# Two quarters of four feed-forward runs with a seven-product down projection

### What does this kernel compute?

```python
def swiglu(h, w_gate, w_up, w_down):
    return (jax.nn.silu(h @ w_gate) * (h @ w_up)) @ w_down

for l in range(DEPTH):                      # DEPTH = 2
    h = rms_norm(x, ffn1_norm[l])
    x = x + 0.5 * swiglu(h, ffn1_w_gate[l], ffn1_w_up[l], ffn1_w_down[l])
    h = rms_norm(x, mix_norm[l])
    z = h @ w_in[l]
    ...                                     # sliding-window attention, spatial gating, pooling
    x = x + y @ w_out[l]
    h = rms_norm(x, ffn2_norm[l])
    x = x + 0.5 * swiglu(h, ffn2_w_gate[l], ffn2_w_up[l], ffn2_w_down[l])
return rms_norm(x, final_norm)
```

### What does the change do?

In runs 0, 3, 4 and 7 the quarters become 6, 6, 6 and 4 chunks, and in the second and third of them the down projection on the two tiles of 512 tokens takes two output chunks, two halves of the hidden chunks (3 each) and the two tiles as a 2 by 2 by 2 block product: seven products of three matmuls (m1 to m7) in place of eight. VectorE makes four sums of hidden values once for each such quarter (`dsum`, into the new buffer `DS`) and four sums of weights for each pair of output chunks (`wsum`). ScalarE copies m1 and m6 on to the next bank and m5 to SBUF; GpSimd adds this copy into `X` for the second tile of both output chunks (`adds`), VectorE adds the other parts (`addd`, `addu`). The first gate and up product of the next quarter, which stood ahead of the last two output chunks, comes after them there. The scratch memory for DMA descriptors is set to 4096. In the mixers' norms the root of the leading 256 tokens takes its bias from an input.

```diff
 QUARTERS = [6, 6, 5, 5]
+EVENED = [6, 6, 6, 4]
+DGE = 4096
...
+HEADAT = 8
+FILLAG = 0
+PAIRED = {0: (1, 2), 3: (1, 2), 4: (1, 2), 7: (1, 2)}
+WSUM_ON = ("dve", "dve", "dve", "dve")
...
+            r.paired = PAIRED.get(r.n, ())
+            r.quarters = EVENED if r.paired else QUARTERS
...
-        o = self.op("act", "root", h, t_act(n, 1), [s.op], [bank], table="sqrt")
+        o = self.op("act", "root", h, t_act(n, 1) + (0.25 if self.hides(nm, a0) else 0.0), [s.op], [bank], table="sqrt")
...
+    def hidden_sums(self, run, q, G):
+        s = run.dsums = run.dsums_of[q] = Step("dsum", c=q, gi=G, run=run)
+        s.up = self.db.take(s)
+        s.prevs = {}
+        m = G // 2
+        first = [run.hid[q, j, t].op for j in range(m) for t in range(2)]
+        s.prevs[1, 0] = self.op("dve", "dsum", (s, 1, 0, m), 0.2 + m * 512 / 1920.0, first, [s.up], cls=0)
+        for i0, i1 in ((0, m - 1), (m - 1, m)):
+            n = (i1 - i0) * 512
+            u1, u2 = ([run.hid[q, m + i, t].op for i in range(i0, i1)] for t in range(2))
+            t1 = s.prevs[1, 0]
+            t2 = s.prevs[2, i0] = self.op("dve", "dsum", (s, 2, i0, i1), 0.2 + n / 1920.0, u2 + [t1], [s.up], cls=-1)
+            s.prevs[3, i0] = self.op("dve", "dsum", (s, 3, i0, i1), 0.2 + n / 1920.0, u2 + first, [s.up], cls=-1)
+            s.prevs[4, i0] = self.op("dve", "dsum", (s, 4, i0, i1), 0.2 + n / 1920.0, u1 + [t2], [s.up], cls=-1)
+    def pair_down(self, run, ld, q, G, d):
+        s = Step("pair", d=d, c=q, gi=G, run=run, load=ld)
+        s.P, s.Q, s.R, s.S = (Step(k, d=d, c=q, run=run, load=ld, up=s) for k in ("dp", "dq", "dr", "ds"))
+        before, run.pair = run.pair, s
+        m = G // 2
+        n = m * 128
+        th = run.dsums.up
+        T = {i: [o for (k, i0), o in run.dsums.prevs.items() if k == i] for i in (1, 2, 3, 4)}
+        b11, b21, b22 = ([run.hid[q, j, t].op for j in js] for js, t in ((range(m), 0), (range(m, G), 0), (range(m, G), 1)))
+        sh = self.sb.take(s)
+        def wsum(i, after, holds):
+            e = WSUM_ON[i - 1]
+            return self.op(e, "wsum", (s, i), t_pool(n) if e == "pool" else 0.1 + n / 1920.0, after, holds)
+        s1 = wsum(1, [ld.op], [sh, ld.old])
+        s2 = wsum(2, [s1], [sh, ld.old])
+        s3 = wsum(3, [ld.op], [sh, ld.old])
+        s4 = wsum(4, [s2], [sh, ld.old])
+        more = self.fbank.more
+        P, S, Q, R = self.fbank.take(s.P, True), self.fbank.take(s.S, True), more.take(s.Q), more.take(s.R)
+        Q.added = R.added = True
+        P.behind = S.behind = more.asked - 2
+        x11, x12 = self.x_ops(*run.tiles[0], (d,)), self.x_ops(*run.tiles[1], (d,))
+        x21, x22 = self.x_ops(*run.tiles[0], (d + 1,)), self.x_ops(*run.tiles[1], (d + 1,))
+        m1 = self.op("pe", "m1", s, t_mm(512, m), [ld.op] + b11, [P, ld.old])
+        m5 = self.op("pe", "m5", s, t_mm(512, m), [s1] + T[1], [S, sh, th])
+        cp1 = self.op("act", "cp1", s, t_act(512), [m1], [P, Q], cls=-1)
+        m6 = self.op("pe", "m6", s, t_mm(512, m), [s2, cp1] + T[2], [Q, sh, th])
+        m2 = self.op("pe", "m2", s, t_mm(512, m), [cp1] + b21 + ([before.P.pe_op] if before else []), [P, ld.old])
+        cp2 = self.op("act", "cp2", s, t_act(512), [m6], [Q, R], cls=-1)
+        eb = self.m5.take(s.S)
+        cp5 = self.op("act", "cp5", s, t_act(512), [m5], [S, eb], cls=-1)
+        m7 = self.op("pe", "m7", s, t_mm(512, m), [s3, cp2] + T[3] + ([before.pe_op] if before else []), [R, sh, th])
+        m3 = self.op("pe", "m3", s, t_mm(512, m), [s4, cp2] + b22 + ([before.Q.pe_op] if before else []), [Q, sh])
+        au = self.op("dve", "addu", s, t_dve(512), [m7] + x22, [R], cls=-1)
+        m4 = self.op("pe", "m4", s, t_mm(512, m), T[4] + [au] + ([before.R.pe_op] if before else []), [R, th, ld.old])
+        a11 = self.op("dve", "addd", s.P, t_dve(512), [m2] + x11, [P])
+        a12 = self.op("dve", "addd", s.Q, t_dve(512), [m3] + x12, [Q])
+        a5 = self.op("pool", "adds", (s, 0), t_pool(512), [cp5, a12], [eb])
+        a6 = self.op("pool", "adds", (s, 1), t_pool(512), [cp5, au], [eb])
+        a21 = self.op("dve", "addd", s.R, t_dve(512), [m4] + x21, [R])
+        s.Q.pe_op = m3
+        s.op = m2
+        s.prevs = (sh, P, Q, R, S, eb)
+        self.x_set(*run.tiles[0], d, a11)
+        self.x_set(*run.tiles[1], d, a5)
+        self.x_set(*run.tiles[0], d + 1, a21)
+        self.x_set(*run.tiles[1], d + 1, a6)
+        run.pairs[q, d] = s
+        for t in range(2):
+            for k in range(2):
+                run.downs[q, d + k, t] = ((s.P, s.Q), (s.R, s))[k][t]
+        s.P.pe_op, s.R.pe_op, s.pe_op = m2, m4, m7
+        ld.users.append(s)
...
+            rest = []
             for d in range(8):
                 if part == 1 and q == cut and d == 6:
                     return
...
-    nc = bass.Bass("TRN2", target_bir_lowering=False)
+    nc = bass.Bass("TRN2", target_bir_lowering=False, dynamic_dma_scratch_size=DGE)
...
+        DS = sb("DS", [128, 4, 3, 512], BF16)
...
+            def d1(s):
+                ff_bank(s.P)
+                halves_in(s, 0, 0)
+                q.wait_ge(fw_in[s.load.slot], s.load)
+                product("m1", s, s.P, rawd(s, 0, 0), hid_half(s, 0, 0), True, s.gi // 2)
+
+            def d5(s):
+                ff_bank(s.S)
+                w_ready(s, 1)
+                sums_in(s, 1)
+                product("m5", s, s.S, wdb(s, 1), DS[:, 0, :, :], True, s.gi // 2)
+
+            def d6(s):
+                w_ready(s, 2)
+                sums_in(s, 2)
+                q.wait_ge(m1_copied, s)
+                product("m6", s, s.Q, wdb(s, 2), DS[:, 1, :, :], False, s.gi // 2)
...
+            def d4(s):
+                sums_in(s, 4)
+                q.wait_ge(u_added, s)
+                product("m4", s, s.R, rawd(s, 1, 1), DS[:, 3, :, :], False, s.gi // 2)
...
+        def pair_sum(s, i):
+            return {1: lambda: (rawd(s, 1, 0), rawd(s, 1, 1), ALU.add),
+                    2: lambda: (wdb(s, 1), rawd(s, 0, 0), ALU.subtract),
+                    3: lambda: (rawd(s, 0, 0), rawd(s, 1, 0), ALU.subtract),
+                    4: lambda: (rawd(s, 0, 1), wdb(s, 2), ALU.subtract)}[i]()
...
+            def cp5(s):
+                m5_free(q, s.S.prevs[0])
+                m = s.run.mix
+                if m is not None:
+                    q.wait_ge(pv_mm, m.pv[m.zb1 - 1, 1])
+                q.wait_ge(m_done["m5"], s)
+                e.activation(out=m5b(s), in_=fb(s.S), func=AF.Copy, scale=halfway(s)).then_inc(
+                    m5_copied.sem, m5_copied.tick(s))
...
+            def wsum(s, i):
+                q.wait_ge(fw_in[s.load.slot], s.load)
+                p = s.prev
+                if p is not None:
+                    for k in ("m3", "m5", "m6", "m7"):
+                        q.wait_ge(m_done[k], p)
+                for j in {2: (1,), 4: (2,)}.get(i, ()):
+                    q.wait_ge(w_summed if WSUM_ON[j - 1] == "pool" else wd_summed, (s, j))
+                a, b, op = pair_sum(s, i)
+                e.tensor_tensor(out=wdb(s, i), in0=a, in1=b, op=op).then_inc(wd_summed.sem, wd_summed.tick((s, i)))
+
+            def earlier(s, d, t):
+                r = s.run
+                if s.c > 0:
+                    x_last(q, r.downs[s.c - 1, d, t])
+                else:
+                    x_ready(q, r.norm.source, d, r.tiles[t][1] - 1)
+
+            def addd(x):
+                s = x.up
+                k, t, p = {"dp": (0, 0, "m2"), "dq": (0, 1, "m3"), "dr": (1, 0, "m4")}[x.kind]
+                q.wait_ge(m_done[p], s)
+                earlier(s, s.d + k, t)
+                v = xs(*s.run.tiles[t], s.d + k)
+                e.scalar_tensor_tensor(out=v, in0=tv(fb(x)), scalar=halfway(s), in1=v, op0=ALU.mult, op1=ALU.add).then_inc(
+                    x_added.sem, x_added.tick(x))
+
+            def addu(s):
+                q.wait_ge(m_done["m7"], s)
+                earlier(s, s.d + 1, 1)
+                v = xs(*s.run.tiles[1], s.d + 1)
+                e.scalar_tensor_tensor(out=v, in0=tv(fb(s.R)), scalar=halfway(s), in1=v, op0=ALU.mult, op1=ALU.add).then_inc(
+                    u_added.sem, u_added.tick(s))
...
+            def adds(s, k):
+                q.wait_ge(m5_copied, s)
+                if k == 0:
+                    q.wait_ge(x_added, s.Q)
+                else:
+                    q.wait_ge(u_added, s)
+                v = xs(*s.run.tiles[1], s.d + k)
+                e.tensor_tensor(out=v, in0=v, in1=tv(m5b(s)), op=ALU.add).then_inc(s_added.sem, s_added.tick((s, k)))
```

More of the change, by code:

```diff
@@ L156, with last_pair @@
     hid: dict = dataclasses.field(default_factory=dict)
+    quarters: tuple = ()
+    paired: tuple = ()
+    dsums: typing.Any = None
+    pair: typing.Any = None
+    pairs: dict = dataclasses.field(default_factory=dict)
+    dsums_of: dict = dataclasses.field(default_factory=dict)
     def last_downs(self, q):
         return [self.downs[q - 1, d, t] for d in (6, 7) for t in range(3) if (q - 1, d, t) in self.downs]
```

(181 more changed lines are left out.)

40 lines of the change are left out of this document (24 added, 16 removed).

### Where does the old version spend its time?

One profiled execution on the slowest core, in us unless ns is written; L12 is line 12 of the kernel. 1 busy time (PEld: TensorE's weight loads), 2 busy tenths in 40 slices (PEclk: granted clock), 3 DMA queues, 4 the chain that ended last, 5 costly groups with the idle time before them and its releaser, 6 DMA issues.

```text
span 2298.3 us, 44431 instructions; the slowest of 8 cores (2290.7 to 2298.3 us)
## 1 busy us (share of the span) xinstructions
PE 2234.7 (97%) x13453; PEld 1185.4 (52%) x13453; DVE 1390.4 (60%) x2570; ACT 955.8 (42%) x2066; POOL 1147.3 (50%) x1352
## 2 busy tenths in 40 slices
PE   6999999999999999999999999999999999999997
PEld 3555566565555454455555555554544655444444
DVE  6654566766555657664457445657577476756446
ACT  3332346524346424432234223474244652335234
POOL 2555424656424646655446454336464164367653
PEclk9999999999999999999999999999999999999998
DMA  7654535344544545544444444444445454357544
GB/s 178 119 91 72 81 63 85 64 72 71 87 65 76 80 76 82 79 74 69 78 66 74 75 75 72 71 87 79 78 77 86 69 90 78 55 85 148 90 73 112
DMA packets 112134, 189.84 MB, mean 83 GB/s; under 512 B 44320, under 2 KB 78240, under 8 KB 111520
## 3 DMA queue, kind: packets, MB, share of 16 engines
q0 software_dynamic: 67760, 166.22, 44.8%
q1 hardware_dynamic: 43728, 20.00, 3.6%
q10 hardware_dynamic: 416, 0.79, 0.1%
HBM read 329.83 MB, written 8.39 MB: 147 GB/s over the span
## 4 chain that ended last, share of the span: by engine, by line
PE 88%; DMA 5%; issue 2%; POOL 2%; DVE 1%; ACT 1%; SPq 0%; POOLq 0%; DVEq 0%; ACTq 0%
PE PS L1521 26%; PE PS L1535 25%; PE PS L1479 22%; PE PS L1601 5%; PE PS L1677 5%; DMA s_PTs<-s_Pm 4%; PE PS L1610 2%; PE PS L1499 1%; POOL s_Pm L2450 1%; PE PS L1627 1%; DMA s_X<-xT 1%; DMA s_FW<-wgu 1%; PE PS L1643 0%; SPq L2544 0%; ACT s_Eb L1936 0%
## 5 line engine op out<-in xcount | busy, mean ns | idle before, releaser
L1521 PE MATMUL PS<-s_aT,s_FW 128*128 128x512 bf16 (+3 forms) x3600 | 683.6, 344 | 0.3 <-DVE s_X L2079 0.2
L1479 PE MATMUL PS<-s_H,s_FW 128*128 128x512 bf16 (+2 forms) x3680 | 617.9, 320 | 1.4 <-DMA s_FW<-wgu 1.3
L2079 DVE SCALAR_TENSOR_TENSOR s_X<-PS,s_X 128x512 f32<-128x512 f32 (+3 forms) x656 | 376.2, 596 | 223.7 <-PE PS L1521 219.6
L1521 PEld LDWEIGHTS PS<-s_aT,s_FW 128*128 128x128 bf16 x3600 | 327.0, 98 | 316.8 <-issue 5.2
L1479 PEld LDWEIGHTS PS<-s_H,s_FW 128*128 128x128 bf16 x3680 | 318.3, 98 | 271.0 <-issue 4.6
L2362 POOL TENSOR_TENSOR s_PTs<-s_FW 128x512 bf16<-128x512 bf16 x204 | 230.9, 1150 | 160.9 <-DMA s_FW<-wgu 97.2
L1810 ACT ACTIVATE s_sqb<-s_X 128x768 bf16<-128x768 f32 (+2 forms) x167 | 125.8, 772 | 243.2 <-DVE s_X L2079 111.6
L2302 POOL DMA_DIRECT2D s_FW<-wdn x128 | 94.5, 738 | 248.1 <-PE PS L1535 151.0
L1803 ACT ACTIVATE s_stm<-PS 128x512 f32<-128x512 f32 x204 | 121.7, 597 | 230.3 <-DVE PS L2049 203.0
L1535 PE MATMUL PS<-s_H,s_FW 128*128 128x512 bf16 x816 | 207.9, 379 | 1.3 <-DMA s_FW<-wgu 0.9
L1535 PE MATMUL PS<-s_QT,s_PTs 128*128 128x512 bf16 x816 | 204.5, 379 | 1.3 <-POOL s_PTs L2362 1.1
(11 more groups left out here) (120 smaller groups left out, 2887.8 us busy)
## 6 DMA issues: line engine op xcount, KB each, us to landing
s_FW<-wgu POOLq DMA_DIRECT2D x176, 512.0 KB, 5.7
s_FW<-wdn POOLq DMA_DIRECT2D x64, 384.0 KB, 4.9
s_FW<-wdn POOLq DMA_DIRECT2D x64, 320.0 KB, 4.5
s_MW<-win POOLq DMA_DIRECT2D x24, 512.0 KB, 5.3
s_MW<-wout POOLq DMA_DIRECT2D x16, 512.0 KB, 5.4
out<-s_X SPq DMA_DIRECT2D x6, 768.0 KB, 7.1
s_X<-xT POOLq DMA_DIRECT2D x4, 768.0 KB, 22.5
s_X<-xT POOLq DMA_DIRECT2D x2, 1536.0 KB, 34.5
```

The source lines that it names most:

```text
L1479: ins = e.matmul(fb(s)[:, 0:n], lhsT=FW[:, s.load.slot, o + k * 128:o + (k + 1) * 128], rhs=H[:, k, s.a0 * 128:s.a1 * 128], start=k == 0, ...
L1521: ins = e.matmul(fb(s)[:, 0:n], lhsT=FW[:, s.load.slot, w0 + j * 128:w0 + (j + 1) * 128], rhs=aT[:, j, l0:l0 + n], start=j == 0, stop=j == ...
L2079: e.scalar_tensor_tensor(out=xs(s.a0, s.a1, s.d), in0=tv(fb(s)[:, 0:n]), scalar=0.5 if r.mode_at(s.c) == "silu" else 0.25, in1=xs(s.a0, s. ...
```

### How fast was the old version?

| | before |
|---|---|
| time, median of 3 runs | 2306.76 us (2305.93 to 2312.38) |
| profiled execution, slowest core's span | 2298.3 us |
| spans of the 8 cores | 2290.7 to 2298.3 us |
| TensorE matmul busy | 2234.7 us, 97% |
| VectorE busy | 1390.4 us, 60% |
| ScalarE busy | 955.8 us, 42% |
| GpSimd busy | 1147.3 us, 50% |
| TensorE share of the chain that ended last | 88% |
| granted TensorE clock, mean of each core | 0.994 to 0.997 |

### Faster or slower?

New time over old: 1.011, so slower.

| | before | after |
|---|---|---|
| time, median | 2306.35 us | 2329.55 us |
| ratio after/before, 95% interval | | 1.011 (1.0092 to 1.0128) |
| profiled execution, slowest core's span | 2298.3 us | 2329.0 us |
| TensorE matmul busy | 2234.7 us | 2228.5 us |
| VectorE busy | 1390.4 us | 1486.6 us |

The change made the kernel slower, by 23 us between the medians and by some 25 us by the ratio.

What follows compares the result with a forecast made beforehand. TensorE was taken to bound the kernel where the change acts: 2306.8 us, less 20.7 for fewer matmuls, plus 10 for waits, gives 2296 us. The range was 2283 to 2316 us.

Steps and rivals of the forecast that it cites:

- 96 matmuls fewer are worth 20.7 us: Paired down projections: 32 pairs need 21 matmuls of 512 columns each in place of 24, at 0.216 us, off TensorE.
- In a stretch of plain down projections: Where the change acts, TensorE is busy for all of 26.00 us, VectorE for 15.51 and ScalarE for 3.24.
- A sum of weights takes 0.35 us: VectorE's four sums per pair: 0.35 us for 384 columns, estimated from 1.217 us for a bf16 sum of 2048 columns.
- GpSimd's adds and ScalarE's copies fit into their idle time: Paired quarters: the work added on GpSimd and ScalarE fits their idle time; no time was added for it.
- 10 us of waits, 1.3 us in a quarter: TensorE waits in the 8 quarters, from VectorE's add before the fourth product, banks held and the chain of copies.
- The strongest way to the other side: VectorE's whole excess and a drained chain cost 4 us a quarter, 32 us, giving 2318 us; slower by over 0.3%: 0.20.
- The split 6, 6, 6, 4 leaves the amount: The new quarters move work but leave its amount; no time was added for them.

### Why the prediction failed

The prediction was 2296 us, faster by 0.5%; measured was 2329.6 us, slower by 1.1% (ratio 1.0092 to 1.0128), above its range of 2283 to 2316 us.

The main cause: VectorE's sums of weights, which read two operands from SBUF (the on-chip memory in which weights, hidden values and `X` lie), are held while GpSimd runs its adds, which read SBUF too. One VectorE add lets GpSimd's adds go, and the sums stand next but one behind it in VectorE's own order, so the two meet. Of the four sums for a pair of output chunks, half of the first and third ones (32 of 64 on the slowest core) met such adds; the mean of the 64 rose to 808 ns, while the second and fourth sums of the same size took 350 ns. The VectorE add that the fourth product needs stands behind them, and TensorE waited for it 21.8 us in 14 waits on the slowest core. With the adds left out and GpSimd filling a buffer with zeros for about as long in their place, the sums took 355 ns, these waits were gone, and the kernel took 2298.1 us: 31 us less than with the adds.

The waits had a second price. In six of the eight quarters a wait of 1.1 us was followed by one of 2.1 us, and behind each of these six the granted clock of the slowest core was at the lower of its two levels for some 3.4 us (0.51 in the quarter shown above, which has 1.00 ahead of the wait); over the eight cores this followed 27 of 48 such waits. Six times 3.4 us at about half speed is 10 us by estimate; with the 21.8 us of waits that makes 32 us, about the difference to the kernel with fills. In the kernel before and in the one with fills the clock did not fall in these quarters.

Point by point:

- *96 matmuls fewer are worth 20.7 us, with no gap between short products.* The count and the spacing held. Products of three matmuls follow each other in 0.64 to 0.65 us, and the count fell by 96 and by 16 more of the last quarter.
- *In a stretch of plain down projections (1240 to 1266 us of the kernel before) VectorE is busy for 15.51 of 26.00 us.* This was misread: only the first half is plain, and from 1253 us on gate and up products run in between. In the plain half VectorE is busy for 9.89 of 13.00 us, so it had less room than the forecast took from the row. That is not what cost the time, as the run with fills shows.
- *A sum of weights takes 0.35 us.* Right for a sum alone (348 to 350 ns), and wrong for those that run while GpSimd adds (two in 2.45 us).
- *GpSimd's adds and ScalarE's copies fit into their idle time.* This is the step that failed. The adds do fit into GpSimd's time, but they were priced on GpSimd's account alone, and their main price is on VectorE: the 64 first and third sums took 49.2 us where 64 x 0.35 would be 22.4 us. With the adds cut to 8 columns they took 20.4 us and the kernel 2289.8 and 2292.8 us.
- *10 us of waits, 1.3 us in a quarter.* The waits for the VectorE add in front of the fourth product alone made 21.8 us, 2.7 us in a quarter, and the time without matmuls grew by 36.9 us on the slowest cores' pages. The clock behind the waits was not in the sum at all; the mean of the cores' granted clocks fell from 0.996 to 0.992, about 8 us.
- *The strongest way to the other side: VectorE's excess of work, 2318 us.* The direction was that of the result, and the waits stood in front of the fourth product as said there, but not for that reason: with the same list of work on VectorE, and GpSimd not reading, those waits went away.
- *The split 6, 6, 6, 4 leaves the amount.* The split, the smaller scratch memory and the second root without the seven products measured 1.0028 (1.0014 to 1.0041), about 6 us slower. Which of the three it is stays open. With it the sum nearly closes: 2302 us of the kernel before beside these runs, - 21 + 6, gives 2287 us, where the kernel with the 8-column adds took 2290 and 2293 us. By this difference, an estimate, 3 us are left for other waits, and 7 us in the kernel with fills, which was 7 us faster than the kernel before. So without the hold the forecast of 2296 us would have come out near in part by luck: its 10 us of waits stood in for the 6 us that it had put at nothing.

The hold could be seen in the kernel before. VectorE's sums of 2048 columns there have a median of 1.22 us, and the prediction took its price from a group in which none was held (mean 1217 ns). Two other groups of that shape have means of 1359 and 1450 ns, and in each the longest sum began while GpSimd was adding (start, us, engine, line, operation):

```profile
50.55 1.64 POOL L2382 TENSOR_TENSOR s_accb<-s_accb,s_sqb 128x768 f32<-128x768 f32 x1 [1.14 <-ACT s_sqb L1810]
50.94 2.33 DVE L2032 TENSOR_TENSOR s_QT<-s_H 128x2048 bf16<-128x2048 bf16 x1
...
53.20 1.21 DVE L2039 TENSOR_TENSOR s_GVN<-s_H 128x2048 bf16<-128x2048 bf16 x1
...
53.75 2.16 POOL L2382 TENSOR_TENSOR s_accb<-s_accb,s_sqb 128x768 f32<-128x768 f32 x1
54.33 2.65 DVE L2036 TENSOR_TENSOR s_QT<-s_H,s_QT 128x2048 bf16<-128x2048 bf16 x1
```

They took 2.33 and 2.65 us, and each ended about 1.1 us behind the GpSimd add that it had met. The sum at 53.20, which began first, took its 1.21 us, and here the GpSimd add behind it was the longer one (2.16 us where such adds have a mean of 1.65). So the price of meeting could have been read from the longest instruction of a group; its fastest mean hid it.

When GpSimd's adds were made to wait until VectorE's sums of the pair after next were done, with all work kept, the median was 2314.7 us beside 2305.6 us of the kernel before (ratio 1.0065, 1.0028 to 1.0102, instead of 1.011): the first and third sums fell to a mean of 457 ns and the waits for the add were gone, but the later adds kept a buffer from ScalarE and delayed GpSimd's next sums. Undoing the overlap by a wait gave back about half of the loss, 14 of 23 us by the medians and 10 of 25 us by the ratios.

### What carries over to other kernels?

Before work is moved to an engine with idle time, look at what it reads and which instructions of the other engines will run beside it: here a VectorE instruction with both operands in SBUF and a GpSimd instruction that reads SBUF did not run side by side, and the price appeared on the engine that started second. In the trace this shows as one line of code with two mean durations; compare the same shape with and without the other engine at work. Where a short chain crosses VectorE, put nothing in front of it in VectorE's order that another engine can hold.

### What did the runs show of the hardware?

A bf16 sum of 128x384 with both operands in SBUF took 0.35 us alone, 0.355 us beside GpSimd fills that write SBUF only, and a pair of them took 2.45 us in place of 0.70 beside two GpSimd adds that read SBUF (2.60 us). In the same kernel the VectorE adds with one operand in PSUM, the memory that TensorE writes its products to, did not lengthen beside GpSimd (684 to 687 ns on average, and 0.68 us for one that ran into GpSimd's adds).

The Trainium skill, "SBUF — State Buffer", section "Who interferes with whom", states that a VectorE instruction with two SBUF inputs contends with a GpSimd instruction that reads SBUF, and not with one that only writes it; the runs agree on both halves, with the numbers above.

On the slowest core TensorE was idle for 3.0 of 6.6 us and its granted clock was then 0.51 for 3.4 us; on another core, with waits of 1.07 and 2.14 us in the same quarter, the clock stayed at 1.00. The lower level is a price that comes on top of some waits, and not of all: over the eight cores it followed 27 of the 48 waits of 2.1 us.
